# Third feed-forward pair of a decoder layer in the plain four-product form, its down block last, and the sample products later among the row tiles

**Profile.** How to read it: one execution, slowest core, us unless ns; L and a number is a source line. 1 busy time by engine, 2 the same in 40 slices (tenths; PEclk the granted TensorE clock), 3 DMA queues, 4 the chain that set the end, 5 groups by cost and what they waited for, 6 DMA issues and landing times.

```text
span 1493.9 us, 28319 instructions
## 1 busy us (share of the span) xinstructions
PE 1429.8 (96%) x11020; PEld 1272.2 (85%) x11020; DVE 1008.2 (67%) x1722; ACT 531.5 (36%) x1004; POOL 191.2 (13%) x192
## 2 busy tenths in 40 slices
PE   5999999999999999899996999999999999999997
PEld 3868887676566787699996999999999999999996
DVE  3405798896466655864688676776776767676777
ACT  2212344354444574724453122231322223222232
POOL 0233000000000000002212111120211112111105
PEclk9899999799999999999999999999999999999998
DMA  9876765554873011541021112111112211112102
GB/s 342 261 228 187 227 189 176 185 171 146 269 237 116 22 50 37 191 127 44 29 61 54 30 57 63 52 43 44 57 30 59 63 50 55 32 57 64 51 32 114
DMA packets 167882, 160.64 MB, mean 108 GB/s; under 512 B 12427, under 2 KB 146419, under 8 KB 167744
## 3 DMA queue, kind: packets, MB, share of 16 engines
q1 hardware_dynamic: 135138, 141.15, 29.9%
q10 hardware_dynamic: 30566, 17.50, 4.0%
q0 software_dynamic: 2048, 0.20, 0.2%
HBM read 142.25 MB, written 13.79 MB: 104 GB/s over the span
## 4 chain that ended last, share of the span: by engine, by line
PE 78%; DVE 12%; issue 4%; ACT 3%; DMA 2%; SPq 1%; POOL 0%; ACTq 0%; DVEq 0%
PE ps L2660 26%; PE ps L2685 16%; PE ps L2304 14%; PE ps L2507 5%; PE ps L2365 3%; PE ps L2405 2%; PE ps L2387 2%; DVE k_page L1025 1%; PE ps L2419 1%; PE ps L2227 1%; DVE pr L1094 1%; DVE t_raw L1479 1%; PE ps L2774 1%; DMA w_ada<-in_w_ada 1%; DVE stick L1117 1%
## 5 line engine op out<-in xcount | busy, mean ns | idle before, releaser
L2685 PE MATMUL ps<-g_buf,w_hi 128*128 128x258 f32 x1280 | 209.0, 285 | 7.4 <-DVE smp_acc L1612 7.4
L2304 PE MATMUL ps<-acts_hi,w_hi 128*128 128x344 f32 (+1 forms) x552 | 184.4, 334 | 2.1 <-DVE w_lo L980 1.1
L2685 PEld LDWEIGHTS ps<-g_buf,w_hi 128*128 128x128 f32 x1280 | 178.6, 191 | 8.8 <-DVE smp_acc L1612 7.6
L2115 ACT ACTIVATE w_hi<-w_raw 128x512 fp32r<-128x512 f32 x144 | 90.7, 630 | 250.2 <-PE ps L2685 204.8
L2304 PE MATMUL ps<-acts_hi,w_lo 128*128 128x344 f32 (+1 forms) x552 | 177.6, 322 | 0.0
L2304 PE MATMUL ps<-acts_lo,w_hi 128*128 128x344 f32 (+1 forms) x552 | 177.6, 322 | 0.0
L1610 DVE SCALAR_TENSOR_TENSOR resT<-ps,modT,resT 128x512 f32<-128x512 f32 x160 | 120.1, 751 | 76.4 <-PE ps L2685 75.7
L1520 DVE TENSOR_TENSOR w_lo<-w_raw,w_hi 128x512 fp32r<-128x512 f32 x144 | 115.8, 805 | 26.7 <-ACT w_hi L2115 26.6
L2660 PE MATMUL ps<-acts_hi,w_hi 128*128 128x258 f32 x640 | 129.5, 284 | 1.5 <-issue 0.9
L2685 PE MATMUL ps<-g_buf,w_lo 128*128 128x258 f32 x640 | 130.4, 285 | 0.0
L2660 PE MATMUL ps<-acts_hi,w_lo 128*128 128x258 f32 x640 | 129.4, 284 | 0.0
(11 more groups left out here) (370 smaller groups left out, 2913.6 us busy)
## 6 DMA issues: line engine op xcount, KB each, us to landing
w_ada<-in_w_ada SPq DMA_DIRECT2D x12, 2048.0 KB, 8.8
w_raw<-in_w_up SPq DMA_DIRECT2D x44, 512.0 KB, 4.9
k_page<-in_cache_fox_k SPq DMA_DIRECT2D x64, 192.0 KB, 3.2
k_page<-in_cache_sb_k SPq DMA_DIRECT2D x64, 192.0 KB, 2.8
k_page<-in_cache_fox_v SPq DMA_DIRECT2D x64, 192.0 KB, 2.8
k_page<-in_cache_sb_v SPq DMA_DIRECT2D x64, 192.0 KB, 3.5
w_raw<-in_w_down SPq DMA_DIRECT2D x40, 256.0 KB, 2.9
w_raw<-in_w_in ACTq DMA_DIRECT2D x15, 512.0 KB, 6.4
```

The source lines that it names most:

```text
L2115: A.activation(wq_hi[:, Q[p, name] % 4], raw_of(p, name), ACT.Copy).then_inc(w_c, 1)
L2304: last = nc.tensor.matmul(bank[0:cols, 0:CH], w[:, n % 2, k, 0:cols], a[:, k, c * CH:(c + 1) * CH], start=k == 0 and w is w_hi and a is ac ...
L2685: last = nc.tensor.matmul(bank[:, c], w[:, k, cols], g_buf[:, k, n, at_:at_ + QC], start=k == 0 and w is hi and n == 0, stop=k == 1 and w ...
```

**Starting point.**

| | before |
|---|---|
| time, median of 3 (lowest to highest) | 1490.64 us (1486.7 to 1493.15) |
| profiled execution, its own time | 1495.42 us |
| its span | 1493.9 us |
| TensorE busy | 1429.8 us (96%) |
| VectorE busy | 1008.2 us (67%) |
| ScalarE busy | 531.5 us (36%) |
| GpSimd busy | 191.2 us (13%) |
| mean granted TensorE clock | 0.977 |

**Task.**

```
h2 = x * (1 + sc2) + sh2
ua, ub = jnp.split(h2 @ w_up, 2, axis=-1)
uc, ffn_conv_new = causal_dwconv(ua, ffn_conv_prev, w_ffn_conv, b_ffn_conv)   # width 3, along the tokens
ffn = (jax.nn.gelu(uc) * ub) @ w_down
x = layer_norm(DN_ALPHA * x + g2 * ffn, ln2_g, ln2_b)
```

**Change tried.** Pair 2 (the third) takes the plain form of pair 1: four products of 48 matmuls, followed by its down block, on accumulators that pair 1 has released (`WHOLE`, `D_ROLES`). The activation sums are needed one pair later, so VectorE's operations on them are spread over pairs 1 and 2, and the replacement of the quarter `acts_hi[:, 0:HK, HT:TOK]` by the fourth sum moves from pair 2 to pair 3. GpSimd forms no weight sums for pair 2. In the tail the products of the sample tokens move from behind three row tiles to behind five, their row tile `TT` from the seventh to the eighth place, and each of the first row tiles gets its second half as soon as the gated values are there.

```diff
-        YSEQ = [0, 1, 2, None, 3, 4, TT, 5, 6, 7]
+        YSEQ = [0, 1, 2, 3, 4, None, 5, TT, 6, 7]
...
-        PRE_Y = 3
+        PRE_Y = YSEQ.index(None)
...
         def products(p):
-            if p == 1:
-                return ("A11", "A12", "A21", "A22")
+            if p < PLAIN:
+                return ("A11", "A12", "A21", "A22", *(("D0", "D1", "D2", "D3") if p % 2 == 0 else ()))
...
+        PLAIN = 3
+        WHOLE = {1: ("ac", "Xd"), 2: ("Xa", "dc")}
+        D_ROLES = {p: "aX" if p < PLAIN else "da" for p in range(2, FT, 2)}
...
# VectorE
             gate(0)
             ahead(1, "A11")
-            dve.wait_ge(u_pm, DONE[1, "A21"])
-            mix(t4_raw, b21[0], t2, ALU.subtract)
-            t_sub(3, 1)
             ahead(1, "A12")
+            conv(1)
             ahead(1, "A21")
             ahead(1, "A22")
-            t_sub(3, 0)
-            conv(1)
-            t_sub(3, 2)
-
-            for p in range(2, FT):
+            t_sub(2, 0)
+            gate(1)
+            ahead(2, "A11")
+            t_sub(2, 2)
+            ahead(2, "A12")
+            conv(2)
+            dve.wait_ge(u_pm, DONE[2, "A21"])
+            mix(t4_raw, b21[0], t2, ALU.subtract)
+            ahead(2, "A21")
+            t_sub(3, 1)
+            ahead(2, "A22")
+            for j in range(4):
+                down_add(2, j)
+                ahead(2, "D%d" % j)
+            mix(t4_raw, t4_raw, b21[1], ALU.add)
+
+            for p in range(PLAIN, FT):
                 ahead(p, "A11")
-                if p == 2:
-                    gate(1)
                 first_half(p)
                 ahead(p, "A12")
-                if p > 2:
-                    gate(p - 1)
-                if p == 2:
-                    mix(t4_raw, t4_raw, b21[1], ALU.add)
+                gate(p - 1)
...
-                    if p == 2:
+                    if p == PLAIN:
                         dve.wait_ge(t_c, 4)
                         V.tensor_tensor(acts_lo[:, 0:HK, HT:TOK], t4_raw, acts_hi[:, 0:HK, HT:TOK].bitcast(F32), ALU.subtract).then_inc(t_s, 1)
...
# TensorE, a unit of the down block
                         if m:
                             pe.wait_ge(d_ev, unit - 1)
+                        elif p < PLAIN:
+                            pe.wait_ge(a_sn, 3 * p - 1)
...
-                        bank = acc("da"[h], p)
+                        bank = acc(D_ROLES[p][h], p)
...
+            pe.wait_ge(a_sn, 2)
+            whole(2, "A11")
+            whole(2, "A12")
+            pe.wait_ge(a_sn, 3)
+            pe.wait_ge(v_g, 2)
+            whole(2, "A21")
+            whole(2, "A22")
+            pe.wait_ge(u_l, 2)
+            for j in range(4):
+                down_block(2, j)
...
# TensorE, the row tiles of the tail
             tile_rows(1)
             tile_down(1, 0)
+            pe.wait_ge(w_s, Q[FT, "D3"] + 1)
+            pe.wait_ge(u_h, FT)
+            tile_down(0, 1).then_inc(y_t, 1)
+            tile_down(1, 1).then_inc(y_t, 1)
             pe.wait_ge(y_f, 2)
             tile_rows(2)
             tile_down(2, 0)
-            pe.wait_ge(u_l, FT)
-            pe.wait_ge(w_s, Q[FT, "D3"] + 1)
-            for at in range(PRE_Y):
-                tile_down(at, 1).then_inc(y_t, 1)
-            pe.wait_ge(y_gs, 2)
-            for m in range(KT):
-                for k in range(2):
-                    last = nc.tensor.matmul(y2_bank(PRE_Y)[:, 0, m * NB:(m + 1) * NB], w_last[:, k, m * P:m * P + P], g_smp[:, k],
-                                            start=k == 0, stop=k == 1)
-            last.then_inc(y_a, 1)
-            for at in range(PRE_Y + 1, len(YSEQ)):
+            tile_down(2, 1).then_inc(y_t, 1)
+            for at in range(3, len(YSEQ)):
...
+                if at == PRE_Y:
+                    pe.wait_ge(y_gs, 2)
+                    for m in range(KT):
+                        for k in range(2):
+                            last = nc.tensor.matmul(y2_bank(at)[:, 0, m * NB:(m + 1) * NB], w_last[:, k, m * P:m * P + P], g_smp[:, k],
+                                                    start=k == 0, stop=k == 1)
+                    last.then_inc(y_a, 1)
+                    continue
```

More of the change, by code:

```diff
@@ L645, in VC @@
         def VC(p, n):
-            return 4 * (p - 2) + n
+            return 4 * (p - PLAIN) + n
         def acts_of(name):
@@ L824, in pair_load @@
                 else:
-                    sp.wait_ge(w_s, Q[p - 2, "A22"] + 1)
+                    sp.wait_ge(w_s, Q[p - 2, products(p - 2)[-1]] + 1)
                 for j in range(2):
@@ L834, in down_load @@
                         sp.wait_ge(w_s, Q[p, "A11"] + 1)
-                        sp.wait_ge(s_sum, VC(p, 3))
+                        if p >= PLAIN:
+                            sp.wait_ge(s_sum, VC(p, 3))
                     else:
-                        sp.wait_ge(w_s, Q[p, ("S3", "D0", "D1")[j - 1]] + 1)
+                        sp.wait_ge(w_s, Q[p, ("S3" if p >= PLAIN else "A21", "D0", "D1")[j - 1]] + 1)
                     src = w_down[:, p - 2:p, 2 * P * j:2 * P * j + 2 * P]
@@ L923, in _ @@
                 pool.wait_ge(u_wl[p % 2], 32 * ((p + 1) // 2))
-                if p >= 3:
+                if p > PLAIN:
                     pool.wait_ge(w_s, Q[p - 1, "S1"] + 1)
@@ L1535, in conv @@
                     dve.wait_ge(p0_c, 2 * NJ - 1)
-                elif p == 1:
-                    dve.wait_ge(a_sn, 2)
+                elif p < PLAIN:
+                    dve.wait_ge(a_sn, 3 * p - 1)
                 else:
@@ L1561, in gate @@
                 else:
-                    dve.wait_ge(v_c, VC(p, 4)) if p > 1 else dve.wait_ge(a_sn, 3)
+                    dve.wait_ge(v_c, VC(p, 4)) if p >= PLAIN else dve.wait_ge(a_sn, 3 * p)
                     dve.wait_ge(u_pm, DONE[p, "A22"])
                     V.tensor_tensor(uc[:, 2:4], uc[:, 2:4], q4(u_b[:]), ALU.mult)
-                    V.tensor_tensor(uc[:, 0:2], uc[:, 0:2], acc("X", p), ALU.mult).then_inc(v_g, 1)
+                    V.tensor_tensor(uc[:, 0:2], uc[:, 0:2], acc(WHOLE[p][1][0] if p < PLAIN else "X", p), ALU.mult).then_inc(v_g, 1)
                 dve.wait_ge(v_g, p + 1)
@@ L2129, in snap @@
                 done = DONE[p, ("A11", "S2", "S3")[n]]
-                if n == 0 and p >= 3:
+                if n == 0 and p > PLAIN:
                     act.wait_ge(v_c, VC(p - 1, 1))
@@ L2143, in gelu @@
                     act.wait_ge(p0_c, 2 * NJ - 1)
-                elif p == 1:
-                    act.wait_ge(a_sn, 2)
+                elif p < PLAIN:
+                    act.wait_ge(a_sn, 3 * p - 1)
                 else:
@@ L2151, in gelu, with whole @@
                 A.activation(u_c[:], u_c[:], ACT.Gelu_apprx_tanh).then_inc(u_g_, 1)
-            def whole(n):
-                act.wait_ge(u_pm, DONE[1, ("A12", "A12", "A22")[n]])
+            def whole(p, n):
+                role = (WHOLE[p][0] + WHOLE[p][1][1])[n]
+                act.wait_ge(u_pm, DONE[p, ("A12", "A12", "A22")[n]])
                 if n < 2:
-                    act.wait_ge(u_d, 3)
-                    act.wait_ge(u_k, 1)
-                A.activation((q4(u_a[:])[:, 0:2], q4(u_a[:])[:, 2:4], q4(u_b[:]))[n], acc("acd"[n], 1), ACT.Copy).then_inc(a_sn, 1)
+                    act.wait_ge(u_d, 3 * p)
+                    act.wait_ge(u_k, p)
+                elif p > 1:
+                    act.wait_ge(v_g, p)
+                A.activation((q4(u_a[:])[:, 0:2], q4(u_a[:])[:, 2:4], q4(u_b[:]))[n], acc(role, p), ACT.Copy).then_inc(a_sn, 1)
             for half, js in ((0, (3, 0, 2)), (1, (0, 3, 2))):
@@ L2174, in _ @@
             t_cast(1)
-            whole(0)
-            whole(1)
+            whole(1, 0)
+            whole(1, 1)
             ahead(1, "A12")
             ahead(1, "A21")
-            whole(2)
+            whole(1, 2)
             ahead(1, "A22")
-            for p in range(2, FT):
+            gelu(1)
+            ahead(2, "A11")
+            whole(2, 0)
+            whole(2, 1)
+            ahead(2, "A12")
+            ahead(2, "A21")
+            whole(2, 2)
+            ahead(2, "A22")
+            for j in range(4):
+                ahead(2, "D%d" % j)
+            for p in range(PLAIN, FT):
                 snap(p, 0)
@@ L2687, in down_block, with whole @@
                         last.then_inc(d_pm, 1)
-            def whole(name, roles):
-                at, ks = Q[1, name] % 4, slice(0, HK) if name[2] == "1" else slice(HK, KT)
-                pe.wait_ge(w_s, Q[1, name] + 1)
+            def whole(p, name):
+                at, ks = Q[p, name] % 4, slice(0, HK) if name[2] == "1" else slice(HK, KT)
+                roles = WHOLE[p][name[1] == "2"]
+                pe.wait_ge(w_s, Q[p, name] + 1)
                 for k in range(HK):
@@ L2695, in whole @@
                         for h in range(2):
-                            bank = acc(roles[h], 1)
+                            bank = acc(roles[h], p)
                             for c in range(2):
@@ L2703, in _ @@
```

(51 more changed lines are left out.)

**Forecast.** TensorE was taken to set the pace, broken only by two long waits on VectorE in the third pair. The terms -16.1 + 2.9 + 2.5 + 1 = -9.7 us gave 1481 us, between 1475 and 1488.

**Outcome.** The kernel now needs 1.0% less time.

The changed kernel took 1474.40 us, the median of 6 runs (1471.17 to 1479.51), beside 1488.67 us (1485.44 to 1495.74) for 6 runs of the kernel before, which include the three that gave 1490.64 us. The ratio is 0.9898, with a 95% interval of 0.9872 to 0.9923: faster by 1.0%, 14.3 us by the medians. I had predicted 1481 us, 1475 to 1488.

The account below looks back on a forecast made before the run.

Parts of the forecast that it names:

- Removed waits and slow matmuls: Third pair: 12.6 us of TensorE waiting and 1.2 + 2.3 us of slow matmuls go, 16.1 us in all.
- Added matmuls: Third pair: 192 matmuls replace seven products of 24, so 24 more at 0.12 us, adding 2.9 us.
- New waits: Some 2.5 us of new waits, at the down block's second unit and the fourth pair's last product.
- The tail: Tail: sample products still 4.25 us, fewer row tiles behind them, first tiles wait for gated values; 1 us added.
- The strongest way to the other side: VectorE falls behind; 12.6 us return in the fourth pair, plus 2.9 us and slow matmuls: about 1494 us; slower given 0.05.
- the second long wait: Third pair, at 822.85: TensorE waits 7.42 us for the first drained down bank while VectorE forms and splits activation sums.
- the first long wait: Third pair, at 807.94: TensorE waits 5.21 us for a weight's low half while VectorE forms and splits activation sums.

**Why the prediction was right in its mechanism and too small in its sum.**

The main cause of the measured gain: in the kernel before, TensorE stood still for 14.15 us between the second and the fourth feed-forward pair and ran some matmuls at the lower clock, for the most part because the third pair, in the form of seven products, needed activation sums that VectorE and ScalarE were still preparing. The plain form needs no sums for 192 matmuls and leaves them time. Unoccupied time fell from 14.15 to 2.32 us, the granted clock rose from 0.93 to 1.00 of full speed, and that stretch took 89.61 instead of 102.67 us. With the third pair changed and the old tail put back it was again 89.58 us, and the kernel took 0.9923 of the time before (0.9899 to 0.9948).

The prediction was 1481 us (9.7 us faster than the first median of 1490.64), with 1475 as the low end; 1474.40 was measured, just outside. Of the 6.6 us between, 2.0 lie in the starting time, which is 1488.67 us with three runs more, and 3.5 in the terms of the sum; the last 1.1 us are within the scatter of the times. The terms:

- Removed waits and slow matmuls, predicted 16.1 us: 12.6 of waiting, the two long waits of 5.21 and 7.42 us in the third pair, and 3.5 of matmuls at half rate behind them. The trace lost 14.15 us of waiting. Two short waits in the same pair, ahead of its second and its last product, were put at nothing without a reason, and that was the largest slip here (rows below). The busy time fell by 1.23 us (88.52 to 87.29) although 24 matmuls of 0.12 us came on top (2.9 us), so by difference 4.1 us of slow matmuls went where 3.5 were predicted.
- Added matmuls, predicted 2.9 us: the count is 24, and every wait-free matmul of this form takes 0.12 us. Right.
- New waits, predicted 2.5 us: there are 2.3 us (0.87 and 1.45). The size was right, but since the old short waits weren't credited the net is only 0.7 us. One of them I placed wrongly: not at the second unit of the down block, which started without a pause, but before the fourth product of the fourth pair, which waits until VectorE has read the accumulator it will overwrite. The other, before that pair's last product, is where I put it. So that the size came out is in part luck.
- The tail, predicted 1 us slower for the first row tiles' waits and for having fewer row tiles left behind the sample products: 47.14 against 47.27 us. With the new tail alone the kernel took 0.9994 of its time (0.9975 to 1.0013), which is too wide to tell 1 us from nothing, and the tail behind the last pair's products took 42.7 to 44.4 us with either order. No run shows this term. The sample products, taken over unchanged at 4.25 us, took 3.63 us in each of the three profiles with the new tail (3.63 to 4.79 with the old), and still the end didn't move.

The two short waits that were left out, TensorE in the kernel before:

```profile
793.80 0.48 PE L2660 MATMUL ps<-acts_hi,w_hi 128*128 128x258 f32 x2 [0.65 <-ACT u_p L2138]
...
849.37 0.47 PE L2660 MATMUL ps<-acts_hi,w_hi 128*128 128x258 f32 x2 [0.88 <-issue]
```

With measured terms the sum is -14.2 + 2.3 + 2.9 - 4.1 - 0.1 = -13.2 us, which is the shorter stretch and the tail of the two traces, split up. So the failed step is the sum of the terms, and in it first the removed waiting, put at 12.6 us from the two long waits alone where 14.15 us went: short waits left out (1.6 us), slow matmuls (0.6), new waits (0.2), and the tail (1.1) account for the 3.5 us between it and -9.7, all four on the same side. The ratio of the times, 0.9898, says 15.2 us (11.5 to 19.1), and the kernel with the old tail 11.5 us (7.7 to 15.0); both intervals hold 13.2. Whether anything else was gained before the second pair stays open: that point came at 756.1, 764.2 and 760.9 us in three profiles with the new third pair, and at 767.0, 758.4, 761.3, 764.0 and 764.8 in five with the old one. These ranges overlap, so I read it as scatter, and the 24 us between the first two spans must not be taken for the gain.

The strongest way to the other side was that VectorE falls behind between two plain pairs, so that both long waits come back in the fourth pair and the time is about 1494 us. It didn't happen: 2.3 us of waiting there.

The reason given for the second long wait, the 7.42 us before the third unit of the down block, was only half right. I wrote that VectorE was busy with the sums; it was in fact idle in part, behind others. VectorE of the kernel before, ahead of the first drain of the down block:

```profile
812.12 2.30 DVE L1479 TENSOR_TENSOR acts_raw<-acts_raw,acts_lo 128x2064 f32<-128x2064 f32 x1
817.00 0.69 DVE L1520 TENSOR_TENSOR w_lo<-w_raw,w_hi 128x512 fp32r<-128x512 f32 x1 [2.58 <-ACT w_hi L2115]
...
821.38 0.69 DVE L1520 TENSOR_TENSOR w_lo<-w_raw,w_hi 128x512 fp32r<-128x512 f32 x1 [1.88 <-ACT w_hi L2115]
821.99 0.75 DVE L1610 SCALAR_TENSOR_TENSOR resT<-ps,modT,resT 128x512 f32<-128x512 f32 x1
```

and ScalarE in the same time:

```profile
814.45 1.93 ACT L2189 ACTIVATE acts_hi<-acts_raw 128x2064 fp32r<-128x2064 f32 x1 [7.38 <-DVE acts_raw L1479]
816.29 1.13 ACT L2115 ACTIVATE w_hi<-w_raw 128x512 fp32r<-128x512 f32 x2
...
820.72 0.63 ACT L2115 ACTIVATE w_hi<-w_raw 128x512 fp32r<-128x512 f32 x1 [2.81 <-DMA w_raw<-in_w_down]
```

Read in order: VectorE's fourth sum (812.12) releases ScalarE's cast of it (814.45), behind which stand the casts of down weights (816.29), behind which VectorE waited 2.58 us; VectorE's subtraction frees a buffer, a down weight is loaded into it, ScalarE waits 2.81 us for that load, VectorE 1.88 us for ScalarE, and only then, in program order, come the drains TensorE needs. With the first drains moved ahead of that subtraction the wait was 4.85 instead of 7.42 us. With the down block moved behind all seven products it was gone, and 6.9 us stood before the last product instead, so the kernel was no faster (0.9992 of its time, 0.9973 to 1.0012). With the work on the sums cut to 8 of 516 columns the 5.21 us wait went, the other was 3.3 us, and from the second pair to the last pair's products the trace took 670.0 us instead of 682.5. Placing two of the sums' splits early again in the changed kernel cost nothing over the same pairs (669.6 against 669.5 us). So it is the plain form that gives the cover; the down block's place alone, among seven products, does nothing, and nor does the place of those two splits. The plain form with the down block among its products was not run, and the place of the fourth sum was not tried alone.

A part of the first long wait probably came from GpSimd. While it formed weight sums for the third pair, VectorE's operations took longer: the first three operations of the convolution took 1.77, 2.19 and 1.23 us in the kernel before, with GpSimd at work (rows of both engines); the third, of 3 columns, ended at 803.24, as GpSimd's sum did at 803.23.

```profile
796.10 3.22 POOL L926 TENSOR_TENSOR misc<-w_raw 128x512 f32<-128x512 f32 x1 [0.69 <-DVE w_lo L1520]
...
798.10 1.77 DVE L1543 TENSOR_SCALAR u_c<-u_a,vecT 128x1032 f32<-128x1032 f32 x1
799.90 2.19 DVE L1547 SCALAR_TENSOR_TENSOR u_c<-u_a,vecT,u_c 128x1020 f32<-128x1020 f32 x1
800.98 2.25 POOL L929 TENSOR_TENSOR w_raw<-w_raw 128x512 f32<-128x512 f32 x1
802.01 1.23 DVE L1548 SCALAR_TENSOR_TENSOR u_c<-u_a,vecT,u_c 128x3 f32<-128x3 f32 x1
```

They took 0.81, 1.28 and 0.22 us in the third pair of the changed kernel, where GpSimd has nothing to do:

```profile
793.29 0.81 DVE L1547 TENSOR_SCALAR u_c<-u_a,vecT 128x1032 f32<-128x1032 f32 x1
794.13 1.28 DVE L1551 SCALAR_TENSOR_TENSOR u_c<-u_a,vecT,u_c 128x1020 f32<-128x1020 f32 x1
795.33 0.22 DVE L1552 SCALAR_TENSOR_TENSOR u_c<-u_a,vecT,u_c 128x3 f32<-128x3 f32 x1
```

The Trainium skill (Advanced Engine Details and Errata, VectorE Performance Modes) states that VectorE's second port to SBUF is shared with GpSimd, so that GpSimd's instructions and those of VectorE in a two-port mode can block each other; the rows of the first of these operations agree, 0.96 us on it. The three together lost 2.9 us, and VectorE had no idle time from there to the weight that TensorE waited for, so an estimate from these rows is that up to 2.9 of the 5.21 us came from GpSimd. It was not isolated: seven products with GpSimd's sums moved elsewhere were not run. GpSimd alone doesn't make the wait, for with the work on the sums cut the same operations were slowed again (2.19 us for the second) and the wait was gone.

**What to carry to other kernels.**

A form with fewer multiplications can cost more than it saves in the first place where it is used, when its preparation is still under way: here 2.9 us of extra TensorE work bought back 16 us of waiting and slow matmuls. Ask how late the engines that prepare the operands are, not which of their results is asked for first: moving the consumer only moved the wait. Sum up all waits of the stretch, the short ones too, against all that will be there after, and check a difference of spans stage by stage before it is taken for the gain.

**What the runs showed of the hardware.**

In the kernel before, the waits of 5.21 and 7.42 us were followed by matmuls at about half rate, 0.43 against 0.24 us a pair; the granted clock was 0.63 of full speed between 815 and 829 us, a stretch with the second wait and matmuls at both rates in it. In the changed kernel the waits of 0.87 and 1.45 us were not followed by slow matmuls.

```profile
815.00:829.00 14.00, 6.58 (x36) 6.37 (x35) 6.20 (x14) 4.17 (x6) 0.00 (x0) 0.63 0.07 20
```

The Trainium skill (TensorE: Matmul & The Clock Gate, What's actually happening) states that a gate halves the array's clock, 2.4 to 1.2 GHz, when the array has been idle; the rows behind the two long waits agree.

The lower clock after the 32 small sample products was not the same from run to run: the eight transposes behind them took 1.95 us in the kernel before, 1.74 in the changed one and 1.07 with the new tail alone, and the tail took 42.7 to 44.4 us with either order of the tiles. TensorE shows no idle time in the sample products ahead of them in any of these three.

The stages before the second pair ended between 756.1 and 767.0 us in eight profiles, a scatter of 10.9 us, not far below the whole gain, though nothing in them had been changed.
